# Larger weight loads in an eight-core hybrid block kernel: pairs and fours of 1 MB units

### What is the reference?

```python
h = _rmsnorm(x, norm_w)
u = einsum('bsd,dn->bsn', h, w_in)
aq, ak, av, az, rq, rk, rv, rz, ga, gr = _split_cols(u)
o_a = _window_attention(aq, ak, av, q_norm_w, k_norm_w, sinks)   # window of 128, ALiBi, sinks
o_r = _retention(rq, rk, rv, ret_gn_w)                           # 8 heads, chunks of 64
y_a = einsum('bsn,nd->bsd', o_a * silu(az), w_br_attn)
y_r = einsum('bsn,nd->bsd', o_r * silu(rz), w_br_ret)
merged = sigmoid(ga) * y_a + sigmoid(gr) * y_r
x = x + einsum('bsd,de->bse', merged, w_out)
```

### Which lines change?

`LOAD_PLAN` gives, for each stretch of units, how many units one load brings: one up to unit 4, two up to 96, four up to 148, two up to 154, one for the last two. The host lays the units of one load side by side, so that each partition's row of a load is contiguous in HBM (16 KB for two, 32 KB for four). A load waits for every slot that it fills, and for the landing of unit `u + count - 1 - max(4, 2 * count)`, which means of the whole load that holds it. All units of a load share one semaphore, that of its first slot; `LANDED` has its count. The ring, the order of the units and all arithmetic stay.

```diff
@@ -76,9 +76,21 @@
 UNITS += [("wide", n) for n in range(sum(kind == "wide" for kind, _ in UNITS), W_END * STEPS)]
 OUT_UNITS = STEPS
 RING = 8
-IN_FLIGHT = 3
+IN_FLIGHT = 4
+LOAD_PLAN = ((4, 1), (96, 2), (148, 4), (154, 2), (156, 1))
 W_SLOTS = 2
 UNIT_ELEMS = DEEP_KT * NB
+
+LOADS = []
+for _until, _count in LOAD_PLAN:
+    LOADS += [(u, _count) for u in range(sum(c for _, c in LOADS), _until, _count)]
+assert sum(c for _, c in LOADS) == len(UNITS)
+LANDED = {}
+_loads_of_slot = [0] * RING
+for _first, _count in LOADS:
+    _loads_of_slot[_first % RING] += 1
+    for _i in range(_count):
+        LANDED[_first + _i] = (_first % RING, 16 * _loads_of_slot[_first % RING])
 
 
 T_IDENT, T_DIST, T_SLOPE, T_ZETA = 0, P, 2 * P, 2 * P + LH
@@ -295,22 +307,30 @@
 
         block = ctx.enter_context(nc.Block())
 
+        def wait_landed(engine, u):
+
+            slot, count = LANDED[u]
+            engine.wait_ge(raw_loaded[slot], count)
+
         @block.sync
         def _(sp):
-            def load_unit(u):
-
-                if u >= RING:
-                    kind, n = UNITS[u - RING]
+            def load_units(u, count):
+
+                for v in range(max(u, RING), u + count):
+                    kind, n = UNITS[v - RING]
                     if kind == "wide":
                         sp.wait_ge(wide_done, n + 1)
                     else:
                         sp.wait_ge(deep_lo, 2 * (n + 1))
-                if u >= IN_FLIGHT:
-                    landed = u - IN_FLIGHT
-                    sp.wait_ge(raw_loaded[landed % RING], 16 * (landed // RING + 1))
-                src = stream[u] if u < len(UNITS) - OUT_UNITS else w_out[u - (len(UNITS) - OUT_UNITS)]
+                landed = u + count - 1 - max(IN_FLIGHT, 2 * count)
+                if landed >= 0:
+                    wait_landed(sp, landed)
+                flat, start = (stream, u) if u < len(UNITS) - OUT_UNITS else (w_out, u - (len(UNITS) - OUT_UNITS))
+                src = flat[start * P:(start + count) * P, :].rearrange("(p c) e -> p (c e)", c=count)
+                slots = slice(u % RING, u % RING + count)
                 if u < LAST:
-                    sp.dma_start(w_raw[:, u % RING, :], src).then_inc(raw_loaded[u % RING], 16)
+                    dst = w_raw[:, slots, :].rearrange("p c e -> p (c e)")
+                    sp.dma_start(dst, src).then_inc(raw_loaded[u % RING], 16)
                     return
 
                 for k in range(OUT_KT):
@@ -323,14 +343,14 @@
             sp.dma_start(tab[:, :], tables).then_inc(tab_loaded, 16)
             sp.dma_start(vec[:, :], vectors).then_inc(vec_loaded, 16)
             sp.dma_start(x_s[:, 1, halves[1]], x[P:SEQ, halves[1]]).then_inc(x_loaded[1], 16)
-            for u in range(DEEP_UNITS):
-                load_unit(u)
+            for first, count in LOADS[:DEEP_UNITS]:
+                load_units(first, count)
             sp.dma_start(x_s[:, 0, :], x[0:P, :]).then_inc(x_loaded[2], 16)
-            for u in range(DEEP_UNITS, len(UNITS)):
-                load_unit(u)
-                if u == Q_T_AT:
+            for first, count in LOADS[DEEP_UNITS:]:
+                load_units(first, count)
+                if first <= Q_T_AT < first + count:
                     sp.dma_start(decay_s[OWN, :], decay).then_inc(decay_loaded, 16)
-                if u == GR_T_AT[0]:
+                if first <= GR_T_AT[0] < first + count:
                     sp.dma_start(res[:, :], x_own).then_inc(res_loaded, 16)
 
             for part in range(OUT_PARTS):
@@ -351,7 +371,7 @@
             def split_hi(n):
 
                 u = UNITS.index(("deep", n))
-                act.wait_ge(raw_loaded[u % RING], 16 * (u // RING + 1))
+                wait_landed(act, u)
                 for e in range(2):
                     s = 2 * n + e
                     if s >= W_SLOTS:
@@ -803,7 +823,7 @@
                 if pair == W_BRR[0] and c % 4 == 0:
 
                     pe.wait_ge(grT_ready, c // 4 + 1)
-                pe.wait_ge(raw_loaded[u % RING], 16 * (u // RING + 1))
+                wait_landed(pe, u)
                 w = w_raw[:, u % RING, :].rearrange("p (k a n) -> p k a n", k=WIDE_KT, a=2)
                 acc = wide_acc[pair % 2]
                 for k in range(WIDE_KT):
@@ -1000,13 +1020,26 @@
         w = w_in[:, col:col + NB].reshape(DEEP_UNITS, DEEP_KT, P, NB)
         deep.append(w.transpose(0, 2, 1, 3).reshape(DEEP_UNITS, P, UNIT_ELEMS))
     by_kind = {"wide": np.concatenate(wide), "deep": np.concatenate(deep)}
-    return np.stack([by_kind[kind][n] for kind, n in UNITS[:-OUT_UNITS]])
+    return by_load(np.stack([by_kind[kind][n] for kind, n in UNITS[:-OUT_UNITS]]), 0)
+
+
+def by_load(units, first_unit):
+
+    import numpy as np
+
+    rows = []
+    for first, count in LOADS:
+        if first_unit <= first < first_unit + len(units):
+            load = units[first - first_unit:first - first_unit + count]
+            rows.append(load.transpose(1, 0, 2).reshape(count * P, UNIT_ELEMS))
+    return np.concatenate(rows)
 
 
 def out_stream(w_out, half):
 
     w = w_out[:, half * HALF:(half + 1) * HALF].reshape(2, OUT_STEPS, 2, P, 2, OUT_PARTS, OUT_NB)
-    return w.transpose(5, 1, 3, 0, 2, 4, 6).reshape(OUT_UNITS, P, UNIT_ELEMS)
+    units = w.transpose(5, 1, 3, 0, 2, 4, 6).reshape(OUT_UNITS, P, UNIT_ELEMS)
+    return by_load(units, len(UNITS) - OUT_UNITS)
 
 
 def build_program(bacc):
```

More of the change, by code:

```diff
@@ L1018, in build_program @@
     x, x_own = given("x", (SEQ, D)), given("x_own", (P, NB))
-    stream = given("stream", (len(UNITS) - OUT_UNITS, P, UNIT_ELEMS))
-    w_out = given("w_out", (OUT_UNITS, P, UNIT_ELEMS))
+    stream = given("stream", ((len(UNITS) - OUT_UNITS) * P, UNIT_ELEMS))
+    w_out = given("w_out", (OUT_UNITS * P, UNIT_ELEMS))
     vectors, tables, decay = given("vectors", (P, V_COLS)), given("tables", (P, T_COLS)), given("decay", (CHUNK, RET_COLS))
```

### Where does the old version spend its time?

One profiled execution on the slowest core, in us unless ns is written; L12 is line 12 of the kernel. 1 busy time (PEld: TensorE's weight loads), 2 busy tenths in 40 slices (PEclk: granted clock), 3 DMA queues, 4 the chain that ended last, 5 costly groups with the idle time before them and its releaser, 6 DMA issues.

```text
span 513.5 us, 4617 instructions; the slowest of 8 cores (503.5 to 513.5 us)
## 1 busy us (share of the span) xinstructions
PE 396.2 (77%) x1944; PEld 182.3 (35%) x1944; DVE 96.4 (19%) x175; ACT 72.0 (14%) x116; POOL 1.4 (0%) x6
## 2 busy tenths in 40 slices
PE   2789678899949879675949999989876666666665
PEld 2543153545415252322416544323323333111143
DVE  2664213432012110101004401011010110200000
ACT  2532110542110210101013211100010000000000
POOL 0000000000000000000000000000000000000000
PEclk9699979899998969998997999999999999999999
DMA  8999999999999999999999999999999999999996
GB/s 256 334 335 323 347 334 333 334 331 315 334 325 323 322 332 325 334 324 317 327 333 331 332 333 327 331 333 327 338 332 339 325 336 332 324 328 324 328 337 199
DMA packets 24212, 166.80 MB, mean 325 GB/s; under 512 B 2880, under 2 KB 3264, under 8 KB 4224
## 3 DMA queue, kind: packets, MB, share of 16 engines
q1 hardware_dynamic: 24128, 166.52, 98.4%
q0 software_dynamic: 64, 0.00, 0.0%
HBM read 166.24 MB, written 0.26 MB: 324 GB/s over the span
## 4 chain that ended last, share of the span: by engine, by line
DMA 86%; PE 10%; DVE 2%; ACT 1%; issue 1%; SPq 1%; DVEq 0%
DMA w_raw<-stream 81%; DMA w_raw<-w_out 6%; PE wide_acc L823 4%; PE deep_acc L775 2%; PE deep_acc L776 1%; PE deep_acc L777 1%; PE wide_acc L842 1%; DVE w_lo L488 1%; ACT w_hi L359 1%; PE mis L745 0%; DVE q_s L597 0%; PE mis L882 0%; DVE q_s L529 0%; DVE q_sq L524 0%; DVE q_ss L525 0%
## 5 line engine op out<-in xcount | busy, mean ns | idle before, releaser
L823 PE MATMUL wide_acc<-w_raw,hT_own 128*64 128x512 f32 x704 | 164.1, 603 | 22.6 <-DMA w_raw<-stream 22.6
L823 PEld LDWEIGHTS wide_acc<-w_raw,hT_own 128*64 128x64 f32 x704 | 45.9, 136 | 119.4 <-issue 79.7
L775 PE MATMUL deep_acc<-w_hi,hT_hi 128*128 128x512 f32 x80 | 39.5, 494 | 29.9 <-DVE w_lo L488 29.9
L488 DVE TENSOR_TENSOR w_lo<-w_raw,w_hi 128x1024 fp32r<-128x1024 f32 x24 | 28.5, 1222 | 131.8 <-ACT w_hi L359 131.6
L818 PE MATMUL wide_acc<-w_raw,uT 128*64 128x256 f32 x256 | 31.2, 385 | 20.0 <-DMA w_raw<-stream 20.0
L823 PE MATMUL wide_acc<-w_raw,grT 128*64 128x512 f32 x128 | 31.0, 604 | 18.9 <-DMA w_raw<-stream 18.8
L776 PE MATMUL deep_acc<-w_lo,hT_hi 128*128 128x512 f32 x80 | 38.0, 475 | 0.0
L777 PE MATMUL deep_acc<-w_hi,hT_lo 128*128 128x512 f32 x80 | 37.4, 468 | 0.0
L823 PE MATMUL wide_acc<-w_raw,gaT 128*64 128x512 f32 x128 | 31.0, 605 | 7.5 <-DMA w_raw<-stream 7.5
L359 ACT ACTIVATE w_hi<-w_raw 128x1024 fp32r<-128x1024 f32 x24 | 24.2, 1048 | 74.5 <-DMA w_raw<-stream 70.3
L775 PEld LDWEIGHTS deep_acc<-w_hi,hT_hi 128*128 128x128 f32 x80 | 19.0, 237 | 43.8 <-DVE w_lo L488 21.1
(11 more groups left out here) (123 smaller groups left out, 189.5 us busy)
## 6 DMA issues: line engine op xcount, KB each, us to landing
w_raw<-stream SPq DMA_DIRECT2D x148, 1024.0 KB, 9.5
w_raw<-w_out SPq DMA_DIRECT2D x7, 1024.0 KB, 9.6
x_s<-x SPq DMA_DIRECT2D x2, 512.0 KB, 4.9
x_s<-x SPq DMA_DIRECT2D x1, 1024.0 KB, 12.5
w_raw<-w_out SPq DMA_DIRECT2D x4, 256.0 KB, 7.7
res<-x_own SPq DMA_DIRECT2D x1, 256.0 KB, 10.2
out<-out_s SPq DMA_DIRECT2D x2, 128.0 KB, 4.6
tab<-tables SPq DMA_DIRECT2D x1, 146.0 KB, 4.7
```

The lines of the kernel that those rows point to most:

```text
L488: nc.vector.tensor_tensor(w_lo[:, s % W_SLOTS].rearrange("p k n -> p (k n)"), w_raw[:, u % RING, e * WIDE_KT * NB:(e + 1) * WIDE_KT * NB], ...
L775: nc.tensor.matmul(dst, hT_hi[:, kt, toks], hi, start=(kt == 0), stop=False)
L823: ins = nc.tensor.matmul(acc[a * CHUNK:(a + 1) * CHUNK, :], own_cols(pair, kt), w[:, k, a, :], start=first, stop=last)
```

### How long did it take before?

| | before |
|---|---|
| time, median of 2 runs | 511.69 us (511.27 to 512.11) |
| the profiled execution's own time | 515.29 us |
| its span, slowest core (core 4) | 513.5 us |
| spans of the eight cores | 503.5 to 513.5 us |
| TensorE busy | 396.2 us (77%) |
| VectorE, ScalarE busy | 96.4 us (19%), 72.0 us (14%) |
| moved by DMA | 166.80 MB, mean 325 GB/s |
| read from HBM | 166.24 MB |

### What happened to the run time?

New time over old: 1.0285, so slower.

The changed kernel takes 530.38 us (median of 11 runs, 523.36 to 537.88); the kernel before, on the same chips, 513.01 us (median of 10). The ratio is 1.0285, interval 1.024 to 1.033: slower by 2.85%, which is 14.6 us of 513.

The account below looks back on a forecast made before the run. The prediction took the kernel as bound by its weight stream: 511.7 us, less 3 for saved completions and 4 for longer rows, plus 2 for gaps and 2 at unit 148, gives 508.7, rounded to 509 us, range 500 to 519.

Parts of the forecast that it names:

- The bound: Whole kernel: bound by its weight stream, so only the stream's rate and moments when its queue runs dry count.
- the gaps of the loads of four: Loads of four: about 2 us of gaps from 320 to 400 us, none from 400 to 480 us.
- The rival that the prediction named: Twelve or so loads of four each find a dry queue, 1 to 1.5 us each: about 526 us; slower by over 2%: 0.11.
- The gains: Weight stream: 88 saved loads with their completions give back 3 us, longer rows 4 us.
- The empty queue at unit 148: Unit 148's load waits for the last load of four, so the queue empties once: 2 us added.
- The end stays as it is: End of the kernel: unchanged, with 3.95 us of matmuls behind the last single loads.

### Why was the prediction wrong?

It forecast 509 us, faster by a hair, in a range of 500 to 519, and gave slower by over 2% a chance of 0.11. The kernel became slower by 2.85%, 14.6 us.

The main cause: loads of four leave a ring of eight slots with two places, and a load into one of them is issued only when its four units have landed and all four are multiplied. On the slowest core this took 26.3 us by the mean of five rounds, and 31.3 us in the first, where the stream needs 25.0 us for eight units. So the stream stopped or thinned out, and that cost 8 of the 14.6 us. Of the 17 us between the forecast and the outcome these gaps are 6, gains that never came are 7, and the end of the kernel and unit 148 are the rest.

**The bound: right.** The kernel was taken as bound by its weight stream, so that only the rate and dry moments of the queue count. That held: in the first 300 us, where the loads are pairs, nothing changed, and every part of the loss found is a stretch in which the stream ran thin or stopped, or work behind its last landing.

**The main cause, mis-sized: the gaps of the loads of four.** The prediction set 10.3 us of multiplication against 12.6 us of transfer, saw 2.3 us left "for issue and start", and put 2 us of gaps on 320 to 400 us and none on 400 to 480. Measured were 6.2 and 1.9 us (DMA rate 309 for 335 GB/s, and 324 for 332, by the mean of the cores). The failed step is that 12.6 us is only the time that the bytes of one load take at the stream's rate, and the comparison with 10.3 leaves out the rest of the landing. A round of two loads of four is landing plus multiplication. The 104 loads of four of the eight cores took 17.1 us from issue to landing by the mean, in part behind bytes of the load ahead. Those that found the queue empty near 340 us still took 12.7 to 16.6 us. On the slowest core it was 16.6: 2.2 us until the first byte, then 14.4 until the last of the 16 engines had finished. With 10.3 us of multiplication that is 26.9 us, more than the 25.2 us (at 333 GB/s) that eight units need. That round measured 28.1 us, with a burst of 11.4 us, and the one before it 31.3, with a burst of 12.3. That an issue has a cost beyond its bytes was in sight ahead of the run: the stores of 128 KB took 4.6 us from issue to landing, of which the bytes are 0.4 us at the stream's rate. The prediction used that row for the single gap at unit 148 and not for the rounds.

The rival that the prediction named, that each load of four finds a dry queue, gave 526 us, and 14.6 us more than 511.7 is 526.3. Its mechanism is about half of what happened. One outright stop of 1.7 to 4.5 us stands near 340 us on seven of the cores (0.4 us on the eighth), and 3.4 of the 6.2 us are lost between 330 and 350 us. Behind it the loads find the queue nearly empty, with 315 GB/s for 335 from 350 to 400 us. The 14.6 us also hold the end of the kernel, which this rival left alone, so that its sum comes out so close is in part luck.

That this cycle is the cause, and not the larger loads as such, four runs show. With pairs up to unit 154 in place of fours, which also takes away the coarse wait at unit 148, the ratio is 1.0023. With the fours cut into 1 MB transfers under the same waits it stays at 1.0322. Breaking the cycle of these 1 MB transfers at either of its two ends gives most back: each megabyte issued when its own slot is free gives 1.0127, each megabyte multiplied as it lands 1.0101, both with the stream full from 320 to 400 us (338 and 339 GB/s).

**TensorE's clock: not in the prediction, and not a cause by itself.** A wait of 6.89 us for a load of four was followed by a burst that began at a granted clock of 0.50 (1.2 of 2.4 GHz), and its first eight matmuls took 3.48 us for 1.94; the clock's mean from 400 to 480 us fell from 1.00 to 0.83. The Trainium skill, page "TensorE: Matmul & The Clock Gate", section "HAM oscillation — how this bites in real kernels", describes this pattern, a wait for DMA between bursts that makes each burst start cold; the trace agrees. Where the cycle is broken, the lower clock costs nothing. The two kernels that break the cycle, by a finer issue or a finer landing, have a mean clock of 0.86 and of 0.99 from 400 to 480 us, and take 518.83 and 518.82 us. Pairs throughout have 0.91 there and lose nothing. In one execution of the kernel before, four cores had a mean clock of 0.81 to 0.86 over the whole span and the other four 0.97, and it took 513.05 us, like the seven beside it (511.94 to 514.66). Inside the cycle of the fours the clock does lengthen what the next load waits for: in the rounds from 311 to 397 us the first matmuls of a burst took 1.5 to 2.9 us longer than at the full clock (3.48 us for 1.94, 6.09 and 6.46 for 3.6). Filling part of the idle time with matmuls raised the clock from 0.83 to 0.92. The stream then ran faster by what is worth 1.9 us, and the ratio was 1.0291, with an interval of 3 us to either side. So how much of the 8 us is the clock's stays open.

**The gains: absent.** The forecast took off 3 us for 88 saved completions and 4 us for longer rows, both estimates with no row behind them. The packets halved over the run, and in the first 300 us, where rows of 8 KB had become 16 KB, the rate was 329.4 GB/s for 329.5. With rows of 32 KB cut back to 8 KB nothing came back either. At these sizes the number of packets did not set the rate. The Trainium skill, page "HBM Reference", section "Specifications (TRN2)", gives two cores that stream from one HBM domain about 358 GB/s each; full stretches of 80 us here have 328 to 341 GB/s on each core, a little under that. No run had a core stream alone, so what sets this rate was not tested.

**The empty queue at unit 148: right in kind.** The load of units 148 and 149 waits for the landing of the last load of four, and 2 us were forecast for that. Letting it wait for units 140 to 143 instead gave about 3 us (1.0285 to 1.0223), with intervals that overlap.

**"The end stays as it is": wrong.** The prediction put the end at nothing. Behind the landing that releases them stand 64 matmuls of 7.1 to 9.9 us, for 32 in up to 4.2 us before. The last pair lands as one, so both of its units are still to be multiplied with the two singles after it, and after a wait at the lower clock. Part of this runs beside the last transfers. What counts for a kernel bound by its stream is the time from the landing of the last weights to the end: 5.4 us by the mean of the cores for 3.7 before, and 7.6 for 3.6 on the slowest core, so 1.7 to 4 us. Pairs throughout have the same 64 matmuls and 4.6 us there. No run took this part alone. The 1.0% that is left when each megabyte is multiplied as it lands, 5 us, holds it and the empty queue at unit 148 together.

The parts are 6.2 + 1.9 + 3 + 1.7 to 4, so 13 to 15 us, for 14.6 measured.

### What carries over to other kernels?

Merging loads divides the number of buffers that a ring has: eight slots were two places for loads of four. Work out the round: the landing from issue to the last byte (17.1 us by the mean here, for 12.6 by bytes alone), plus the consumer's time for all that one load brings, against the stream's time for the whole ring. If it is not clearly shorter, each round costs the stream the difference, however low the consumer's mean load is, and a consumer that slows down after idle time makes it larger. And a coarse wait bites where the size of the loads changes and at the very end: look there for an empty queue and for a pile of work behind the last landing.

### What was unexpected of the hardware?

- Rows of 16 KB in place of 8 KB, and so half the packets of the stream, left its rate where it was: 329.4 and 329.5 GB/s over the first 300 us with all eight cores streaming.
- An issue into an empty queue showed no traffic for 1.0 to 2.2 us on the eight cores. On the slowest it was 2 us, twice: 0 GB/s from 342 to 344 us and from 490 to 492 us. On a queue that is kept full this start is hidden.
- A lower clock of TensorE beside a full stream cost nothing: with pairs throughout its mean was 0.91 from 400 to 480 us for 1.00 before, at a ratio of 1.0023; and an execution of the kernel before with 0.81 to 0.86 on four of its cores took 513.05 us.
